# One neighbour block per core instead of two in a hybrid convolution and attention layer

### What does this kernel compute?

```python
def mixer_layer(x, norm_g, w_in, w_dw, b_dw, ln_g, ln_b, w_pw, sink, w_out):
    h = rms_norm(x, norm_g)
    z = h @ w_in                                  # D_MODEL 2048 -> 5632
    c_val, c_glu, c_gate, q, k, v, a_gate = jnp.split(z, split_points, axis=-1)
    q, k = apply_rope(q, pos), apply_rope(k, pos)
    # gated input, 31-tap depthwise convolution, layer norm, silu, pointwise matmul
    conv_out = conformer_conv(c_val, c_glu, w_dw, b_dw, ln_g, ln_b, w_pw) * jax.nn.silu(c_gate)
    # block of 128 queries against 3 blocks of keys: its own and one on each side
    attn_out = banded_sink_attention(q, k, v, sink) * jax.nn.silu(a_gate)
    mix = jnp.concatenate([conv_out, attn_out], axis=-1) @ w_out
    return x + mix                                # then a final rms_norm
```

### Which lines change?

The token stream of a core has 33 blocks instead of 34: one neighbour block (the left one, the right one, or zeros) ahead of the own ones. Its keys and values are stored at both ends of the buffers in DRAM; the masks are those of before and hide the end that is no neighbour. The edge tokens for the convolution are written to a buffer of their own, each side times a factor of 1 or 0 that a new small input holds. The numbers of all later blocks fall by one.

```diff
-FRONT = [1, 2, 3, 4, 0, 33] + list(range(5, 33))
+FRONT = [1, 2, 3, 4, 0] + list(range(5, 33))
...
     if j == 0:
-        return {1: [4, 5], 3: [6], 5: [7], 6: [8], 8: [9]}.get(s, [])
+        return {1: [4], 3: [5], 5: [6], 6: [7], 8: [8]}.get(s, [])
...
-        hTe = at("hTe", Z + 32768, [128, 16, 256], BF16)
+        hTe = at("hTe", Z + 32768, [128, 16, 128], BF16)
+        hTx = at("hTx", Z + 36864, [128, 16, 32], BF16)
...
 (SyncE)
-            e.dma_start(out=csh[:, :, 0:128], in_=cs_d[:, :, 0:128]).then_inc(csh_in, 16)
-            e.dma_start(out=csh[:, :, 128:256], in_=cs_d[:, :, STREAM - 128:STREAM]).then_inc(csh_in, 16)
+            e.dma_start(out=edge[:, :], in_=edge_d).then_inc(edge_in, 16)
+            e.dma_start(out=csh[:, :, :], in_=cs_d[:, :, 0:128]).then_inc(csh_in, 16)
...
                     e.dma_start(out=kt_d[:, :, 0:128], in_=khst[:, :, 0:128]).then_inc(halo_out, 16)
-                    e.dma_start(out=kt_d[:, :, STREAM - 128:STREAM], in_=khst[:, :, 128:256]).then_inc(halo_out, 16)
+                    e.dma_start(out=kt_d[:, :, STREAM - 128:STREAM], in_=khst[:, :, 0:128]).then_inc(halo_out, 16)
...
                     e.dma_start(out=v_d[:, 0, :], in_=vhst[:, 0, :]).then_inc(halo_out, 16)
-                    e.dma_start(out=v_d[:, 33, :], in_=vhst[:, 1, :]).then_inc(halo_out, 16)
+                    e.dma_start(out=v_d[:, 33, :], in_=vhst[:, 0, :]).then_inc(halo_out, 16)
...
 (TensorE)
-                        ins = e.matmul(pb[:, 32 * i:32 * i + 32], lhsT=w3[:, k, 128 * i:128 * i + 128], rhs=hTe[:, k, 112:144], start=(k == 0), stop=(k == 15))
+                        ins = e.matmul(pb[:, 32 * i:32 * i + 32], lhsT=w3[:, k, 128 * i:128 * i + 128], rhs=hTx[:, k, :], start=(k == 0), stop=(k == 15))
...
-                            project(("kh", kc), weights(0), 128 * kc, hTe, 0, 256)
-                        value_blocks(("vh",), weights(1), hTe, 0)
+                            project(("kh", kc), weights(0), 128 * kc, hTe, 0, 128)
+                        value_blocks(("vh",), weights(1), hTe, 0, 1)
                     if j == 0:
+                        if s == 2:
+                            e.wait_ge(hTx_done, 2)
                         glu_halo(s - 2, wt)
...
 (ScalarE)
-                            swap_halves(("kh", kc), 256)
-                        v_copy(("vh",), vhst[:, :, :])
+                            swap_halves(("kh", kc), 128)
+                        v_copy(("vh",), vhst[:, :, :], 1)
...
 (VectorE, norm_gain)
+                if j < 0:
+                    e.wait_ge(edge_in, 16)
+                    e.wait_ge(ht_done, 10)
+                    e.tensor_scalar(out=hTx[:, :, 0:16], in0=hTe[:, :, 112:128], scalar1=edge[:, 0:1], scalar2=None, op0=ALU.mult).then_inc(hTx_done, 1)
+                    e.tensor_scalar(out=hTx[:, :, 16:32], in0=hTe[:, :, 0:16], scalar1=edge[:, 1:2], scalar2=None, op0=ALU.mult).then_inc(hTx_done, 1)
...
-                            rope(("kh", kc), 256, csh, khst[:, kc, :], krope_done)
+                            rope(("kh", kc), 128, csh, khst[:, kc, :], krope_done)
```

More of the change, by code:

```diff
@@ L17 @@
 STREAM = OWN + 256
+NBLK = 33
+ROUTED = 9
 NT = 8
@@ L42, in fronts @@
     if j == 0:
-        return {1: [4, 5], 3: [6], 5: [7], 6: [8], 8: [9]}.get(s, [])
+        return {1: [4], 3: [5], 5: [6], 6: [7], 8: [8]}.get(s, [])
     if j < NT - 1 and s in (1, 2, 3, 5):
-        return [6 + 4 * j + (1, 2, 3, 5).index(s)]
+        return [5 + 4 * j + (1, 2, 3, 5).index(s)]
     return []
@@ L63, in scaled_fronts @@
     far = fronts(*W0_ORDER[i]) if i < len(W0_ORDER) else []
-    return [n for n in next_fronts(j, s) if n < 10] + [n for n in far if n >= 10]
+    return [n for n in next_fronts(j, s) if n < ROUTED] + [n for n in far if n >= ROUTED]
 def front_home(n):
@@ L70, in front_home @@
         return 0, n
-    if n < 6:
-        return -1, n - 4
-    return (n - 6) // 4 + 1, (n - 6) % 4
+    if n == 4:
+        return -1, 0
+    return (n - 5) // 4 + 1, (n - 5) % 4
 def ht_ready(j):
-    return (8, 20)[j] if j < 2 else 20 + 16 * (j - 1)
+    return (8, 18)[j] if j < 2 else 18 + 16 * (j - 1)
 LAG = 5
@@ L164, in tensor_order @@
         for n in fronts(j, s):
-            if n < 10:
+            if n < ROUTED:
                 front(n)
@@ L279, in build_nc @@
     nc = bass.Bass("TRN2", target_bir_lowering=False)
-    xs = nc.dram_tensor("xs", [STREAM, D], F32, kind="ExternalInput").ap()
+    xs = nc.dram_tensor("xs", [128 * NBLK, D], F32, kind="ExternalInput").ap()
     wsl = nc.dram_tensor("wsl", [NSLOT, 128, 4096], F32, kind="ExternalInput").ap()
@@ L286, in build_nc @@
     masks_d = nc.dram_tensor("masks", [128, 3 * 384], F32, kind="ExternalInput").ap()
-    cs_d = nc.dram_tensor("cs", [128, 2, STREAM], F32, kind="ExternalInput").ap()
+    cs_d = nc.dram_tensor("cs", [128, 2, 128 * NBLK], F32, kind="ExternalInput").ap()
+    edge_d = nc.dram_tensor("edge", [128, 2], F32, kind="ExternalInput").ap()
     y = nc.dram_tensor("y", [OWN, D], F32, kind="ExternalOutput").ap()
@@ L323, in build_nc @@
         mhalf = at("mhalf", C + 1888, [128, 1], F32)
+        edge = at("edge_sb", Z + 44032, [128, 2], F32)
         mx = [at(f"mx{i}", C + 1920 + 32 * i, [128, 4], F32) for i in range(2)]
@@ L334, in build_nc @@
         xn = [at(f"xn{i}", Z + 24576 + 4096 * i, [128, D], BF16) for i in range(2)]
-        hTe = at("hTe", Z + 32768, [128, 16, 256], BF16)
+        hTe = at("hTe", Z + 32768, [128, 16, 128], BF16)
+        hTx = at("hTx", Z + 36864, [128, 16, 32], BF16)
         xt = [at(f"xt{i}", Z + 32768 + 4096 * i, [128, D], BF16) for i in range(2)]
-        khst = at("khst", Z + 40960, [128, 2, 256], BF16)
-        vhst = at("vhst", Z + 41984, [128, 2, 256], BF16)
-        csh = at("csh", Z + 43008, [128, 2, 256], F32)
+        khst = at("khst", Z + 40960, [128, 2, 128], BF16)
+        vhst = at("vhst", Z + 41984, [128, 1, 256], BF16)
+        csh = at("csh", Z + 43008, [128, 2, 128], F32)
         cs0 = [at(f"csa{i}", Z + 49152 + 4096 * i, [128, 2, 512], F32) for i in range(2)]
@@ L390, in build_nc @@
         const_in, csh_in, gfin_in, mask_in = sem("const_in"), sem("csh_in"), sem("gfin_in"), sem("mask_in")
+        edge_in, hTx_done = sem("edge_in"), sem("hTx_done")
         xin_in = [sem(f"xin_in{i}") for i in range(4)]
@@ L501, in load_x @@
             def load_x(n):
-                if n < 34:
+                if n < NBLK:
                     if n >= 6:
@@ L511, in store_xn @@
                 e.wait_ge(xn_done, n + 1)
-                if n >= 14:
-                    e.wait_ge(xt_in[n % 2], 64 * ((n - 14) // 2 + 1))
+                if n >= ROUTED + 4:
+                    e.wait_ge(xt_in[n % 2], 64 * ((n - ROUTED - 4) // 2 + 1))
                 e.dma_start(out=xn_d[n % 4, :, :], in_=xn[n % 2][:, :]).then_inc(xn_out[n % 2], 16)
             def load_xt(n):
-                e.wait_ge(xn_out[n % 2], 16 * ((n - 10) // 2 + 1))
-                if n < 12:
+                e.wait_ge(xn_out[n % 2], 16 * ((n - ROUTED) // 2 + 1))
+                if n < ROUTED + 2:
                     e.wait_ge(pe_unit, unit_value[("vgh", 7)])
                 else:
-                    e.wait_ge(xtr_done, n - 11)
+                    e.wait_ge(xtr_done, n - ROUTED - 1)
                 for a in range(4):
@@ L663, in _ @@
             load_x(5)
-            e.dma_start(out=csh[:, :, 0:128], in_=cs_d[:, :, 0:128]).then_inc(csh_in, 16)
-            e.dma_start(out=csh[:, :, 128:256], in_=cs_d[:, :, STREAM - 128:STREAM]).then_inc(csh_in, 16)
+            e.dma_start(out=edge[:, :], in_=edge_d).then_inc(edge_in, 16)
+            e.dma_start(out=csh[:, :, :], in_=cs_d[:, :, 0:128]).then_inc(csh_in, 16)
             for j, s in W0_ORDER:
                 for n in next_fronts(j, s):
-                    if n >= 10:
+                    if n >= ROUTED:
                         load_xt(n)
@@ L917, in project, with value_blocks @@
                 ins.then_inc(pe_unit, 1)
-            def value_blocks(key, wt, src, t0):
+            def value_blocks(key, wt, src, t0, blocks=2):
                 pb = claim(key)
                 w3 = wt[:, :].rearrange("p (k c) -> p k c", k=16)
-                for i in range(2):
+                for i in range(blocks):
                     for k in range(16):
@@ L1035, in _ @@
                     if (j, s) == HALO:
-                        e.wait_ge(ht_done, 12)
+                        e.wait_ge(ht_done, 10)
                         for kc in range(2):
-                            project(("kh", kc), weights(0), 128 * kc, hTe, 0, 256)
-                        value_blocks(("vh",), weights(1), hTe, 0)
+                            project(("kh", kc), weights(0), 128 * kc, hTe, 0, 128)
+                        value_blocks(("vh",), weights(1), hTe, 0, 1)
                     if j == 0:
+                        if s == 2:
+                            e.wait_ge(hTx_done, 2)
                         glu_halo(s - 2, wt)
                 for n in fronts(j, s):
```

(31 more changed lines are left out.)

### Where does the old version spend its time?

One profiled execution on the slowest core, in us unless ns is written; L12 is line 12 of the kernel. 1 busy time (PEld: TensorE's weight loads), 2 busy tenths in 40 slices (PEclk: granted clock), 3 DMA queues, 4 the chain that ended last, 5 costly groups with the idle time before them and its releaser, 6 DMA issues.

```text
span 2048.5 us, 33431 instructions; the slowest of 8 cores (2041.0 to 2048.5 us)
## 1 busy us (share of the span) xinstructions
PE 1991.8 (97%) x10784; PEld 981.7 (48%) x10784; DVE 1296.9 (63%) x1871; ACT 985.2 (48%) x1856; POOL 146.8 (7%) x231
## 2 busy tenths in 40 slices
PE   4999999999999999999999999999899999999998
PEld 3554555455544555544445555554444444444443
DVE  3446656665545556668888878788565575566563
ACT  4342343134101111159988888888753344345331
POOL 1100000000231222000000000000000000000000
PEclk9999999999999999999999999999999999999999
DMA  9986775575396796561124121215744433443333
GB/s 217 201 224 198 199 214 161 168 202 178 96 227 163 205 228 200 184 151 62 37 86 116 52 73 52 88 47 123 169 183 166 183 147 142 185 163 147 147 127 139
DMA packets 81063, 309.68 MB, mean 151 GB/s; under 512 B 8192, under 2 KB 42112, under 8 KB 56960
## 3 DMA queue, kind: packets, MB, share of 16 engines
q1 hardware_dynamic: 75136, 269.79, 40.6%
q0 software_dynamic: 5760, 37.75, 11.2%
HBM read 242.63 MB, written 102.50 MB: 168 GB/s over the span
## 4 chain that ended last, share of the span: by engine, by line
PE 93%; DVE 2%; DMA 2%; issue 1%; ACT 1%; POOL 0%; DVEq 0%; SPq 0%; POOLq 0%; ACTq 0%
PE bank L916 55%; PE bank L1017 22%; PE bank L1004 5%; PE bank L925 3%; PE bank L963 2%; PE bank L971 2%; PE bank L953 2%; DMA ws<-wsl 1%; PE bank L944 1%; PE bank L943 1%; PE bank L991 1%; PE bank L992 1%; DMA hx_d<-S 1%; DVE mx L1411 1%; DMA xin<-xs 0%
## 5 line engine op out<-in xcount | busy, mean ns | idle before, releaser
L916 PE MATMUL bank<-hT,ws 128*128 128x512 bf16 x5376 | 1199.8, 381 | 15.0 <-DVE ag L1390 6.8
L916 PEld LDWEIGHTS bank<-hT,ws 128*128 128x128 bf16 x5376 | 523.6, 98 | 631.1 <-issue 26.8
L1122 ACT ACTIVATE th<-bank 128x512 f32<-128x512 f32 x200 | 116.0, 580 | 574.5 <-PE bank L916 547.0
L1017 PE MATMUL bank<-ws,mixC 128*128 128x512 bf16 x1024 | 241.9, 379 | 0.4 <-DVE mixC L1493 0.4
L1017 PE MATMUL bank<-ws,mixM 128*128 128x512 bf16 x1024 | 241.9, 379 | 0.0
L1191 ACT ACTIVATE junk<-r 128x512 bf16<-128x512 f32 x128 | 79.9, 624 | 284.6 <-DVE r L1504 257.3
L1504 DVE TENSOR_TENSOR r<-r,bank 128x512 f32<-128x512 f32 x128 | 86.9, 683 | 128.7 <-PE bank L1017 127.8
L1017 PEld LDWEIGHTS bank<-ws,mixC 128*128 128x128 bf16 x1024 | 100.1, 98 | 121.4 <-issue 0.9
L1017 PEld LDWEIGHTS bank<-ws,mixM 128*128 128x128 bf16 x1024 | 100.2, 98 | 120.8
L1133 ACT ACTIVATE P<-sc,nm 128x385 bf16<-128x385 f32 x256 | 154.8, 609 | 2.6 <-DVE nm L1413 1.1
L1346 DVE STREAM_TRANSPOSE S<-hst 128x512 bf16<-128x512 bf16 (+1 forms) x64 | 153.2, 2393 | 0.8
(11 more groups left out here) (109 smaller groups left out, 1855.9 us busy)
## 6 DMA issues: line engine op xcount, KB each, us to landing
xin<-xs SPq DMA_DIRECT2D x32, 1024.0 KB, 10.1
ws<-wsl POOLq DMA_DIRECT2D x32, 1024.0 KB, 15.6
hT<-ht_d SPq DMA_DIRECT2D x16, 2048.0 KB, 14.9
r<-xs SPq DMA_DIRECT2D x32, 1024.0 KB, 4.9
y<-r SPq DMA_DIRECT2D x31, 1024.0 KB, 3.8
ht_d<-hT SPq DMA_DIRECT2D x8, 2048.0 KB, 7.2
xn_d<-xn SPq DMA_DIRECT2D x24, 512.0 KB, 6.2
xt<-xn_d SPq DMA_DIRECT2D x96, 128.0 KB, 4.0
```

The costliest lines, as they stand in the source:

```text
L916: ins = e.matmul(pb[:, 0:n], lhsT=w3[:, k, col:col + 128], rhs=src[:, k, t0:t0 + n], start=(k == 0), stop=(k == 15))
L1017: ins = e.matmul(pb[:, :], lhsT=(mixC, mixM)[kh][j % 2][:, k, blk * 128:blk * 128 + 128], rhs=w8[:, k, :], start=(kh == 0 and k == 0), sto ...
L1122: e.activation(out=t[:, 0:n], in_=banks[bank_of[key]][:, c0:c0 + n], func=AF.Tanh, scale=0.5).then_inc(done, 1)
```

### What were the times without the change?

| | us |
|---|---|
| time, median of 3 runs | 2050.74 |
| lowest and highest run | 2049.48, 2052.69 |
| profiled execution, span of its slowest core (core 3) | 2048.5 |
| its fastest core (core 1) | 2041.0 |
| TensorE busy in it | 1991.8 |
| VectorE busy in it | 1296.9 |
| ScalarE busy in it | 985.2 |

### What did the forecast say?

TensorE was taken to bound the kernel almost everywhere, busy throughout from 140 to 200 us. Savings of 2.2, 1.7 and 1.7 us summed to 5.7 us, giving 2045 us, 0.28% less, range 2040 to 2049.5.

### What happened to the run time?

About level: a run takes 0.22% less time than it did.

| | before | after |
|---|---|---|
| time, median (10 runs each, one chip), us | 2050.62 | 2046.14 |
| span of the slowest core in the profiled execution, us | 2048.5 | 2044.8 |
| mean span of its 8 cores, us | 2044.7 | 2040.1 |
| TensorE busy, slowest core, us | 1991.8 | 1987.7 |

The kernel became faster by 4.5 us, 0.22%: the ratio is 0.9978, with a 95% interval of 0.9969 to 0.9988. The medians are over all ten runs, and the ratio leaves out the slow ones, one before (2121 us) and two after (2172 and 2441 us), the latter with a lower granted clock. The prediction was 2045 us.

A forecast was written before the change was run, and what follows sets the result against it.

The forecast's parts named there:

- The size of the saving: TensorE between 49 and 66 us: transposes about 2.2 us, keys 1.7 and values 1.7 less, in sum 5.7 us.
- the wait for weights "stays as it is, or shrinks": TensorE's 2.83 us wait at 86.13 us: its load is issued about 5.7 us earlier too, so no saving is lost.
- The other side: Weights still land at 85.8 us because DMA queues limit; TensorE waits 5.7 us longer, about 2052 us; slower: chance 0.04.
- Faster by over 0.2%: Outcome for the whole kernel's time, chance 0.69, against 0.27 for within 0.2% and 0.04 for slower.

### Why was the prediction right, and where it was off?

**What bounds the kernel.** The prediction took TensorE to be busy without a gap from 140 us on, so that whatever is saved ahead of it stays saved. That held: from the start of the second tile's values to the end the cores took 1909.6 us before and 1909.5 after.

**The size of the saving.** It was put at 5.7 us: 2.2 for the second block's transposes and the idle around them, 1.7 for keys on 128 columns instead of 256, 1.7 for one block of values instead of two. Measured, TensorE needed 25.00 us for that part of the program before and 19.12 after, on all eight cores: 5.88 us, 2.4 + 1.7 + 1.75.

**That it is this work and not the lighter transfer.** The main cause of the 4.5 us is the work removed from TensorE in the first tile. With only that work put back, on tokens that were in SBUF anyway and with one transfer of 1 MB less, the second tile's values began at 135.1 us, as before the change (135.1); in the change they begin at 130.6. With only the 1 MB put back they began at 132.8, and TensorE's part stayed at 19.12 us.

The lighter transfer still has a share, in how much of the saving is kept. Counted from the start of the first tile's values, which itself differs by over 1 us between executions, the second tile's values began at 93.4 us before, at 88.9 in the change, at 92.8 and 93.2 with the work put back (two executions) and at 90.9 with the load put back. So the lighter transfer alone was worth 0.2 to 0.6 us, the removed work alone about 2.5, and the two together 4.6. With eight cores in each mean and up to 3.5 us of scatter between them, the figure of 2.5 is uncertain by over 1 us.

**The step that was mis-sized: the wait for weights "stays as it is, or shrinks".** With this step the prediction put what is given back at nothing, and 1.3 us were given back: this is why 5.88 us became 4.5. The prediction looked at one wait of one core, for the load that GpSimd issues behind the first chunk's transpose, and argued that this issue moves along with TensorE. It did: 70.80 us before, 64.22 after on the same core, and that core's wait fell from 2.83 to 1.48 us. Over the eight cores this wait averaged 1.27 us before and 1.24 after, so it stayed as it was, but as the balance of two things: with the removed work put back beside the lighter transfer it averaged 0.15 us, so fewer bytes alone nearly end it, and TensorE's earlier arrival opens it again.

What the prediction left out lies ahead of that wait. The weight loads of the second and the third chunk are issued before the removed work. Counted from the start of the first tile's values, the second chunk's weights landed at 20.0 to 21.7 us before, and TensorE needed them at 25.0. In the change TensorE needs them at 19.1, and on three of the eight cores they landed at 20.3 to 21.0 us: a new wait of 1.6 to 2.1 us opened there, 0.7 us on the mean over all eight. Of the rest of the 1.3 us, about 0.5 are slower matmuls behind waits and 0.1 other idle time. The place is not fixed: in another execution of the change, on another chip, that wait stood on one core only, with 1.0 us, and the loss lay in later waits.

The DMA engines are full from 60 to 115 us (a share of 0.99 to 1.01 on every core in the change), and a schedule in which TensorE arrives 5.9 us sooner meets weights that cannot all come 5.9 us sooner. Waiting, with the slower matmuls behind it, grew from 4.0 to 5.3 us on the mean over the cores (68.45 and 69.77 less the 64.43 us that the stretch takes with no wait at all). With the same transfers but the work put back it was 3.4 us (67.78): the earlier arrival cost 2.0 us, and the lighter transfer gave back 0.7 of it.

That this is a matter of the full DMA engines was shown by cutting six token loads to a sixteenth in the change, and the same blocks and the second neighbour block in the kernel before: the weights landed after some 10 us instead of 14.4 to 14.6, the waits went in both but for one of 1.46 us on one core, and on the cores without waits the two kernels then differed by the whole 5.88 us. No run changed the time of issue of the two early loads alone, so whether an earlier issue of theirs would win back the new wait is not shown.

**The other side.** The way to a slower kernel was that the weights keep their landing times and TensorE waits for all that it saved. The load that it named moved along instead (its matmuls start at 78.2 us on the same core, against 86.1 before); the second chunk's load, which it did not name, did keep its landing time on three cores. Under a quarter of the saving went that way: 1.3 of 5.9 us.

**Range and direction.** 2046.14 us lies 1.1 us above the 2045 forecast, inside 2040 to 2049.5. Faster by over 0.2% was called the likeliest, and 0.22% was measured, with an interval that reaches from 0.12% to 0.31%: the direction is clear, but that it came out on that side of 0.2% is in part luck. The distance of 1.1 us is what the two sizes leave, the saving put 0.2 us too low and the loss 1.3 us too low; the interval of the time alone, 2.5 to 6.4 us, would not tell 4.5 from 5.9.

### What carries over to other kernels?

Work taken off the engine that bounds a kernel is worth its own length only until that engine meets the next thing that can be late; here a stretch with full DMA engines lay right behind, and it took back 1.3 of 5.9 us. When pricing such a change, list every transfer that the engine will now need sooner, and ask of each whether its issue hangs on the removed work (then it moves along) or comes ahead of it (then a wait can open). And read such waits on all cores: which load was late differed from core to core, and the slowest one sets the time.

### What did the runs show of the hardware that was not expected?

After a wait of about 2 us the following 32 matmuls of 512 columns took 8.75 us on some cores and 7.07 on others: 8.75 after 1.97 us of idle on core 0 and 7.07 after 2.08 us on core 7, at the same place of the same execution, and 7.07 after 1.48 us on core 3. From 60 to 90 us core 0's granted clock was 0.94, and that of cores 3 and 7 was 1.00. The Trainium skill, "TensorE: Matmul & The Clock Gate", section "What's actually happening", says that the throttled clock is TensorE's default and activity releases it. The trace agrees that the clock falls behind idle time, but the length of the idle time alone did not tell whether it fell. So a wait of the same length cost 2 us on one core and 3.7 on another. Core 0, the slowest after, had two such slow groups, 1.7 and 1.4 us over 7.07.
